# The final norm moved into the expert stage of a decoder-trunk kernel

## Chip, cores and metric

The kernel runs on one core of a Trainium2 chip. The metric is the device time of one execution in microseconds (us), lower is better. The core has TensorE (PE in the rows), VectorE (DVE), ScalarE (ACT), GpSimd (POOL) and the SyncE queue (SP), and 16 DMA engines that all queues share. Queue q1 carries what SP issues, q10 what ACT issues, q0 what POOL issues.

## What is computed

The reference is a decoder trunk on 2048 tokens of width 1024, in float32: a token mixer, a cross attention, a mixture of experts, and a last RMSNorm. The change touches the mixture and the norm:

```python
# hierarchical_moe: top-2 of 16 experts per token; the 4096 (token, expert) rows are sorted by
# expert, each expert's rows padded to blocks of 128, and every block goes through one expert
def expert_block(args):
    xb, e = args
    hid = jax.nn.silu(xb @ w_g[e]) * (xb @ w_u[e])
    return hid @ w_d[e]
...
contrib = ys[dest] * gate_s[:, None]
y = jax.ops.segment_sum(contrib, tok_s, num_segments=t_)
...
x = x + y.reshape(b_, s_, d_)
return rmsnorm(x, norm_final_g)      # x * rsqrt(mean(x*x) + 1e-6) * g
```

## The kernel before

Phases run one after another; each phase is a block with one program per engine, and a barrier of all engines lies between blocks. `route_phase` sorts the rows and writes `rows`, `outs`, `weight` (one column per block of 128 rows) and an integer `table` with, for each of the `NBLK` = 47 blocks, its expert, whether the expert changes there, and where its run began, and in column `TOTAL` the number of blocks that hold rows. With these inputs 39 blocks hold rows (624 gate/up matmuls of each kind, 16 to a block), so blocks 39 to 46 are empty.

`expert_phase` goes through all 47 blocks. TensorE, ScalarE, VectorE and SyncE use a loop of pairs of blocks (`steps`, L2130 to L2139). For block b POOL gathers 128 rows of `h4` into `exp_xg` (L2188), TensorE turns them (L2343), ScalarE and VectorE split them in two float32r parts `exp_xT` (L2243, L2291), TensorE multiplies by gate and up, ScalarE and VectorE make `exp_hid`, it is turned and multiplied by down, and the two halves of `exp_y`, times the gate, come from ScalarE (L2278) and VectorE (L2309). POOL then adds the 128 rows of `exp_y` into `x3` in DRAM with an indirect accumulating DMA, the scatter (L2209). An empty block skips its matmuls only; its rows are gathered, turned, split and scattered like others (into spare rows of `x3` behind the tokens). SyncE loads an expert's raw weights into `raw` (2 MB gate, 2 MB up, 2 MB down; L2079, L2084) when a block changes the expert; ScalarE and VectorE split them into `exp_wh` (L2253) and `exp_wl` (L2300).

What sets the order around the change is POOL's queue, first in, first out. In step b it holds: gather(b+2), the copy of the gates of b into `exp_gcol` (L2197), scatter(b-1). A gather is a wait for the turned rows of block b-2's buffer, a copy of one column of `rows` into `exp_idx` (L2185), a wait for that copy, and the DMA. A scatter is a wait until all scatters before it have landed (L2202), a copy of one column of `outs` into `exp_oidx` (L2204), waits for both halves of `exp_y`, and the DMA. Most of the 47 steps stand in a loop of pairs (L2226).

`combine_phase` (L2408) starts after the barrier behind the last scatter. It goes over 16 tiles of 128 tokens with four buffers: SyncE loads `comb_xin` from `x3` (L2427), ScalarE sums the squares (L2447), POOL adds eps and takes the power -0.5 (L2436, L2438), VectorE multiplies by that and by the gain `comb_gb` into `comb_res` (L2470), ScalarE's queue stores it (L2452). A load waits for VectorE to have read its buffer four tiles ago.

Of the kernel before, what the change touches and what calls it, by code (L numbers as in the profile page):

```python
# [44 lines left out]
NBLK = (2 * SEQ + EXPERTS * (P - 1)) // P  # L45
# [1813 lines left out]
TOTAL = 4 * NBLK  # L1859


def route_phase(nc, c, b_rg, b_re, logits, rows, outs, weight, table, preload):
# [6 lines left out]
    with ExitStack() as ctx:  # L1869
# [31 lines left out]
        with nc.Block() as block:  # L1901
# [46 lines left out]
            def _(dve):  # L1948
# [113 lines left out]
                dve.tensor_copy(table[:, TOTAL:TOTAL + 1], endb[:, EXPERTS - 1:EXPERTS])  # L2062
                dve.wait_ge(hot_used, 2 * NT // ROUND)
# [24 lines left out]
def expert_phase(nc, c, h4, w_gate, w_up, w_down, rows, outs, weight, table, x3, raw, first_in):  # L2088
# [13 lines left out]
    with ExitStack() as ctx:  # L2102
# [3 lines left out]
        idx = [sb(f"idx{u}", [P, 1], I32) for u in range(2)]  # L2106
# [4 lines left out]
        oidx = [sb(f"oidx{u}", [P, 1], I32) for u in range(2)]  # L2111
# [6 lines left out]
        gu_dma, dn_dma, gu_raw, dn_raw, idx_ok, pool_go, y_out, passed, gate_ok = (sem(n) for n in (  # L2118
            "gu_dma", "dn_dma", "gu_raw", "dn_raw", "idx_ok", "pool_go", "y_out", "passed", "gate_ok"))
        out_idx_ok, y_free = sem("out_idx_ok"), sem("y_free")  # L2120
        x_in = [sem(f"x_in{u}") for u in range(2)]

# [17 lines left out]
        with nc.Block() as block:  # L2140
            @block.sync
            def _(sp):
# [33 lines left out]

                steps(sp, step)

            @block.gpsimd
            def _(pool):  # L2180
                def gather(b, u):
# [5 lines left out]
                    pool.sem_inc(pool_go, 1)  # L2187
                    pool.indirect_dma_start(out=xg[u][:], out_offset=None, in_=h4[:, :],  # L2188
                                            in_offset=bass.IndirectOffsetOnAxis(ap=idx[u][:, 0:1], axis=0)
                                            ).then_inc(x_in[u], 16)  # L2190

                def gates(b, u):
# [4 lines left out]
                    pool.tensor_copy(gcol[u][:], weight[:, bass.ds(b, 1)]).then_inc(gate_ok, 1)  # L2197

                def scatter(b, u, first=False):

                    if not first:
# [7 lines left out]
                    pool.indirect_dma_start(out=x3[:, :], out_offset=bass.IndirectOffsetOnAxis(ap=oidx[u][:, 0:1], axis=0),  # L2209
                                            in_=y[u][:], in_offset=None, compute_op=ALU.add).then_inc(y_out, 16)  # L2210

                def step(b, u):
                    gather(b + 2, u)
                    gates(b, u)
                    scatter(b - 1, 1 - u)

                pool.sem_inc(y_free, 1)
                gather(0, 0)
                gather(1, 1)
                gather(2, 0)  # L2220
                gates(0, 0)
                gather(3, 1)
                gates(1, 1)
                scatter(0, 0, first=True)
                step(2, 0)
# [3 lines left out]
                for b in (NBLK - 2, NBLK - 1):  # L2229
                    gates(b, b % 2)  # L2230
                    scatter(b - 1, 1 - b % 2)
                scatter(NBLK - 1, (NBLK - 1) % 2)
                pool.wait_ge(y_out, 16 * NBLK)

            @block.scalar
            def _(act):
# [43 lines left out]
                steps(act, step)  # L2280

            @block.vector
            def _(dve):
# [47 lines left out]
                steps(dve, step)  # L2331

# [75 lines left out]
def combine_phase(nc, c, x3, gain, out):  # L2408

    DEPTH = 4  # L2410
    with ExitStack() as ctx:
        sb, ps, sem = alloc(nc, ctx, "comb")
        R = range(DEPTH)
        xin, res = ([sb(f"{n}{u}", [P, D]) for u in R] for n in ("xin", "res"))
        gb, sq = sb("gb", [P, D]), sb("sq", [P, DEPTH, D])
        ss, ms, rs = ([sb(f"{n}{u}", [P, 1]) for u in R] for n in ("ss", "ms", "rs"))
        g_in, ss_ok, ms_ok, rs_ok, done = (sem(n) for n in ("g_in", "ss_ok", "ms_ok", "rs_ok", "done"))
        x_in, stored = ([sem(f"{n}{u}") for u in R] for n in ("x_in", "stored"))

        with nc.Block() as block:  # L2420
            @block.sync
            def _(sp):
                for t in range(NT):
                    u = t % DEPTH
                    if t >= DEPTH:
                        sp.wait_ge(done, t - DEPTH + 1)
                    sp.dma_start(xin[u][:], x3[t * P:(t + 1) * P, :]).then_inc(x_in[u], 16)  # L2427
                    if t == 0:
                        sp.dma_start(gb[:], gain.partition_broadcast(P)).then_inc(g_in, 16)  # L2429

            @block.gpsimd
            def _(pool):
                for t in range(NT):
                    u = t % DEPTH
                    pool.wait_ge(ss_ok, t + 1)
                    pool.tensor_tensor(ms[u][:], ss[u][:], c.eps[:, 0:1], ALU.add).then_inc(ms_ok, 1)  # L2436
                    pool.wait_ge(ms_ok, t + 1)
                    pool.tensor_tensor(rs[u][:], ms[u][:], c.half[:, 0:1], ALU.pow).then_inc(rs_ok, 1)  # L2438

            @block.scalar  # L2440
            def _(act):
                def square(t):
                    u = t % DEPTH
                    act.wait_ge(x_in[u], 16 * (t // DEPTH + 1))
                    if t >= DEPTH:
                        act.wait_ge(rs_ok, t - DEPTH + 1)  # L2446
                    act.activation(sq[:, u, :], xin[u][:], ACT.Square, scale=D ** -0.5, accum_out=ss[u][:]).then_inc(ss_ok, 1)  # L2447

                def store(t):
                    u = t % DEPTH  # L2450
                    act.wait_ge(done, t + 1)
                    act.dma_start(out[t * P:(t + 1) * P, :], res[u][:]).then_inc(stored[u], 16)  # L2452

                for t in range(NT + 2):
                    if t < NT:
                        square(t)
                    if t >= 2:
                        store(t - 2)
                for u in R:
                    act.wait_ge(stored[u], 16 * (NT // DEPTH))  # L2460

            @block.vector
            def _(dve):
                dve.wait_ge(g_in, 16)
                for t in range(NT):
                    u = t % DEPTH
                    dve.wait_ge(rs_ok, t + 1)
                    if t >= DEPTH:
                        dve.wait_ge(stored[u], 16 * (t // DEPTH))  # L2469
                    dve.scalar_tensor_tensor(out=res[u][:], in0=xin[u][:], scalar=rs[u][:, 0:1], in1=gb[:],  # L2470
                                             op0=ALU.mult, op1=ALU.mult).then_inc(done, 1)


def trunk(nc, x, mem, norm_mix_g, w_in, w_gla_a2, b_gla_a, gla_norm_g, diff_norm_g, lambda_q1, lambda_k1,
# [12 lines left out]
    with ExitStack() as ctx:  # L2487
# [30 lines left out]
        with ExitStack() as cross:  # L2518
# [9 lines left out]
            table = cross.enter_context(nc.sbuf_tensor("table", [P, TOTAL + 1], I32))  # L2528
            with ExitStack() as expert:
                raw = expert.enter_context(nc.sbuf_tensor("raw", [P, RAW_COLS], F32))  # L2530
                first_in = sem("first_in")

                def load_first(sp):
                    load_gate_up(sp, raw, w_e_gate[0], w_e_up[0], 0, first_in)
                    load_down(sp, raw, w_e_down[0], 0, first_in)

                route_phase(nc, c, b_router_grp[0], b_router_exp[0], logits, rows, outs, weight, table, load_first)
                expert_phase(nc, c, h4, w_e_gate[0], w_e_up[0], w_e_down[0], rows, outs, weight, table, x3, raw, first_in)
            combine_phase(nc, c, x3, norm_final_g, out)
# [24 lines left out]
```

## Time and profile before

| what | us |
|---|---|
| median of 3 runs (2881.39 to 2891.96) | 2884.12 |
| the profiled execution, as timed | 2884.46 |
| its span in the trace | 2882.4 |
| route stage's last write to the first gather's issue | 2035.4 to 2037.5 |
| scatter of block 38, the last with rows, issued | 2763.11 |
| scatters of the 8 empty blocks issued | 2770.51 to 2821.19 |
| first load of the combine phase issued | 2832.72 |
| last VectorE instruction starts | 2877.07 |

The execution's time less its span is 2.06 us, outside of the profiled part. The times in rows count from the span's start. The whole span has TensorE busy for 87% and VectorE for 42%; those shares average over stages of different kinds, so the last 120 us are read by themselves.

### The profile page before, as it was taken

To read this page: it belongs to the slowest core of one execution; us is meant where nothing else is said; L and a number is where in the kernel's file an instruction comes from. 1 tells how busy PE (TensorE), PEld (TensorE's weight loads), DVE (VectorE), ACT (ScalarE), POOL (GpSimd) and SP (SyncE) were. 2 spreads that over 40 slices of the span, in tenths; PEclk is the share of its full clock that TensorE was granted. 3 is DMA by queue.
4 is the path that set the end of the run, shared out by engine and by line. 5 is a ranking of instruction groups with operands and counts; after the bars stand their busy time and mean duration, and the time that the engine had idled before them with its cause. 6 is when DMAs were issued, how large, how long until landed. Compare 5 with 4: busy or idle time off the path is not lost. (4 is left out here: it accounts for less than half of the span.)

```text
span 2882.4 us, 40495 instructions
## 1 busy us (share of the span) xinstructions
PE 2516.5 (87%) x14176; PEld 2099.5 (73%) x14176; DVE 1212.8 (42%) x2171; ACT 973.8 (34%) x1801; POOL 429.3 (15%) x714
## 2 busy tenths in 40 slices
PE   7999789998697988887995999995799999999950
PEld 6888688887586766556884888884688888888840
DVE  4222233333554657563211333334455554545432
ACT  4222221121553556553001222221244443434332
POOL 1000011111313132211000000000121222122232
PEclk9999899999798989998997999997799999999975
DMA  6333334443513142235534221223365776566357
GB/s 203 145 125 117 141 140 149 164 161 100 198 50 112 57 139 67 100 106 194 209 118 162 88 87 58 87 81 124 123 203 170 233 233 203 176 198 225 101 112 259
DMA packets 202276, 412.06 MB, mean 143 GB/s; under 512 B 18448, under 2 KB 96560, under 8 KB 200240
## 3 DMA queue, kind: packets, MB, share of 16 engines
q1 hardware_dynamic: 186320, 352.83, 35.1%
q0 software_dynamic: 13536, 49.29, 7.1%
q10 hardware_dynamic: 2304, 8.39, 0.7%
q8 instruction: 74, 1.21, 0.2%
q14 instruction: 42, 0.34, 0.0%
HBM read 276.77 MB, written 133.69 MB: 142 GB/s over the span
## 5 line engine op out<-in xcount | busy, mean ns | idle before, releaser
L2348 PE MATMUL exp_gups<-exp_wh,exp_xT 128*128 128x512 f32 x624 | 250.8, 402 | 4.8 <-DVE exp_wl L2300 3.5
L2349 PE MATMUL exp_gups<-exp_wl,exp_xT 128*128 128x512 f32 x624 | 247.2, 396 | 0.0
L2350 PE MATMUL exp_gups<-exp_wh,exp_xT 128*128 128x512 f32 x624 | 247.1, 396 | 0.0
L2300 DVE TENSOR_TENSOR exp_wl<-raw,exp_wh 128x1024 fp32r<-128x1024 f32 x192 | 220.9, 1220 | 20.4 <-ACT exp_wh L2253 19.3
L844 PE MATMUL mid_job<-hts,mid_w 128*128 128x256 f32 x1536 | 192.0, 283 | 18.0 <-POOLq L645 10.0
L844 PEld LDWEIGHTS mid_job<-hts,mid_w 128*128 128x128 f32 x1536 | 185.3, 190 | 21.0 <-DVE mid_w L737 10.5
L1593 PE MATMUL cross_sc<-wqk,cross_hT 128*128 128x512 f32 x768 | 185.3, 401 | 2.0 <-DVE cross_hT L1762 2.0
L445 PE MATMUL front_job<-front_w,hts 128*128 128x512 f32 x768 | 184.8, 398 | 1.8 <-DVE hts L355 1.4
L2253 ACT ACTIVATE exp_wh<-raw 128x1024 fp32r<-128x1024 f32 x192 | 185.5, 1053 | 1.4 <-issue 0.4
L1593 PE MATMUL cross_acc<-cross_wvo,cross_pT 128*128 128x512 f32 x768 | 179.5, 393 | 0.0
L1593 PEld LDWEIGHTS cross_sc<-wqk,cross_hT 128*128 128x128 f32 x768 | 145.8, 192 | 35.5 <-DVE cross_hT L1762 2.4
L445 PEld LDWEIGHTS front_job<-front_w,hts 128*128 128x128 f32 x768 | 143.8, 190 | 35.4 <-DVE hts L355 1.8
L1593 PE MATMUL out_acc<-out_w,out_oT 128*128 128x512 f32 x720 | 166.9, 391 | 0.0
L1593 PEld LDWEIGHTS cross_acc<-cross_wvo,cross_pT 128*128 128x128 f32 x768 | 143.8, 189 | 29.4
L1186 ACT ACTIVATE diff_pr<-diff_pr,diff_nmx 128x128 f32<-128x128 f32 (+15 forms) x128 | 152.5, 1191 | 8.5 <-DVE diff_nmx L1283 8.5
L1391 PE MATMUL diff_ops<-diff_v,diff_aT 128*128 128x128 f32 x1088 | 154.4, 284 | 0.0
L1593 PEld LDWEIGHTS out_acc<-out_w,out_oT 128*128 128x128 f32 x720 | 134.1, 188 | 27.2
L1283 DVE CUSTOM_DVE_ANT_0 diff_pr<-diff_sps,diff_tab,diff_nmx 128x512 f32<-128x512 f32 (+2 forms) x192 | 117.1, 647 | 73.3 <-PE diff_sps L1358 73.1
L1379 PE MATMUL diff_tps<-all_ident,diff_pr 128*128 128x128 f32 x544 | 96.7, 295 | 54.0 <-DVE diff_pr L1297 53.2
L1391 PEld LDWEIGHTS diff_ops<-diff_v,diff_aT 128*128 128x128 f32 x1088 | 141.8, 201 | 0.0
L2348 PEld LDWEIGHTS exp_gups<-exp_wh,exp_xT 128*128 128x128 f32 x624 | 117.7, 189 | 32.5 <-DVE exp_wl L2300 3.9
L2350 PEld LDWEIGHTS exp_gups<-exp_wh,exp_xT 128*128 128x128 f32 x624 | 117.6, 188 | 28.8
(309 smaller groups left out, 4392.7 us busy)
## 6 DMA issues: line engine op xcount, KB each, us to landing
raw<-in_w_e_gate SPq DMA_DIRECT2D x16, 2048.0 KB, 13.3
raw<-in_w_e_up SPq DMA_DIRECT2D x16, 2048.0 KB, 18.1
raw<-in_w_e_down SPq DMA_DIRECT2D x16, 2048.0 KB, 9.0
hl<-hts SPq DMA_DIRECT2D x8, 2048.0 KB, 10.4
hts<-hl SPq DMA_DIRECT2D x7, 2048.0 KB, 10.6
front_xin<-in_x SPq DMA_DIRECT2D x16, 512.0 KB, 5.5
hi_d<-mid_qk_hi SPq DMA_DIRECT2D x32, 256.0 KB, 3.6
lo_d<-mid_qk_lo SPq DMA_DIRECT2D x32, 256.0 KB, 4.0
```

The costliest lines, as they stand in the source:

```text
L445: last = pe.matmul(job[:, j % 4, :], hts[t // 2 % 2][:, a, k, (t % 2) * P:(t % 2 + 1) * P], w[:, b, k, col:col + 512], start=(k == 0 and a ...
L844: last = pe.matmul(job[:, (6 * n + h + h // 2) % 3, m * GT:(m + 1) * GT], w[:, a, k, cols], buffer(n)[:, b, k, :], start=(k == 0 and a == ...
L1186: act.activation(pr[w][m][:, 0:(i + 1) * P], pr[w][m][:, 0:(i + 1) * P], ACT.Exp, scale=-1.0, bias=nmx[w][:, m, chunks(i) - 1:chunks(i)], ...
L1283: dve.tensor_tensor_reduce(pr[w][m][:, cols], sps[:, 2 * ((first(n) + k) % 2) + m, 0:width(i, k)], tab[n // NT % 2][:, at:at + width(i, k) ...
L1379: last = pe.transpose(tps[:, bank[n, k], b, :], pr[n % 3][0][:, k * W + b * P:k * W + (b + 1) * P], c.ident[:])
L1391: last = pe.matmul(ops[:, n % 2, 0:DV], aT[:, g % 4, b, :], v[n // NT % 2][:, t, :], start=(t == 0), stop=(t == i))
L1593: last = pe.matmul(dst, left[:, a, k, :], right[:, b, k, cols], start=(n == 0), stop=(n == len(passes) - 1))
L2253: act.activation(wh[:, cols], raw[:, cols], ACT.Copy).then_inc(s[name], 1)
L2300: dve.tensor_tensor(wl[:, cols], raw[:, cols], wh[:, cols].bitcast(F32), ALU.subtract).then_inc(s[name], 1)
L2348: pe.matmul(dst, left[:, 0, k, :], wh[:, cols], start=first, stop=False)
L2349: pe.matmul(dst, left[:, 0, k, :], wl[:, cols], start=False, stop=False)
L2350: return pe.matmul(dst, left[:, 1, k, :], wh[:, cols], start=False, stop=last)
```

## The change

The combine phase is gone, and its work is the end of `expert_phase`. SyncE loads the gain at that phase's start. Behind its own steps it waits until the raw weights of the last change have been split and until the scatters of all blocks that hold rows have landed; then it issues 16 loads of `x3`, 12 tiles into `raw` and 4 into a new buffer `more`, and behind them 16 stores, each when its tile is normed. The number of the last change comes from a new column `LAST` of the table, one more VectorE instruction in `route_phase`. ScalarE, VectorE and POOL have the norm's instructions behind their last block; VectorE multiplies in place. ScalarE's square of tile t waits for the factor of tile t-2. POOL's program for the 47 blocks is written out without a loop; gather and scatter take their index column straight from `rows` and `outs`, so the two index copies, their semaphores and their waits are gone.

```diff
+                dve.scalar_tensor_tensor(out=table[:, LAST:LAST + 1], in0=bt[0][:, NBLK - 1:], scalar=1.0, in1=bt[3][:, NBLK - 1:],
+                                         op0=ALU.add, op1=ALU.max)
...
+                sp.dma_start(gb[:], gain.partition_broadcast(P)).then_inc(gb_in, 16)
                 steps(sp, step)
+                blocks = sp.value_load(table[0:1, TOTAL:TOTAL + 1], min_val=1, max_val=NBLK)
+                last = sp.value_load(table[0:1, LAST:LAST + 1], min_val=1, max_val=NBLK)
+                sp.wait_ge(s["gu_ok"], last * KC + 1)
+                sp.sem_inc(raw_free, 1)
+                sp.wait_ge(s["dn_ok"], last * ND + 1)
+                sp.sem_inc(raw_free, 1)
+                sp.wait_ge(y_out, blocks * 16)
+                sp.sem_inc(raw_free, 1)
+                for t in range(NT):
+                    sp.dma_start(final(t), x3[t * P:(t + 1) * P, :]).then_inc(res_in[t], 16)
+                for t in range(NT):
+                    sp.wait_ge(normed, t + 1)
+                    sp.dma_start(out[t * P:(t + 1) * P, :], final(t)).then_inc(stored, 16)
+                sp.wait_ge(stored, 16 * NT)
...
-                    pool.tensor_copy(idx[u][:], rows[:, bass.ds(b, 1)]).then_inc(idx_ok, 1)
-                    pool.wait_ge(idx_ok, b + 1)
...
-                    pool.tensor_copy(oidx[u][:], outs[:, bass.ds(b, 1)]).then_inc(out_idx_ok, 1)
-                    pool.wait_ge(out_idx_ok, b + 1)
...
-                with pool.Fori(1, (NBLK - 3) // 2) as pair:
-                    step(2 * pair + 1, 1)
-                    step(2 * pair + 2, 0)
...
+                for b in range(NBLK):
+                    if b + 2 < NBLK:
+                        gather(b + 2)
+                    gates(b)
+                    if b:
+                        scatter(b - 1)
+                scatter(NBLK - 1)
+                for t in range(NT):
+                    pool.wait_ge(ss_ok, t + 1)
+                    pool.tensor_tensor(ms[:, t:t + 1], ss[:, t:t + 1], c.eps[:, 0:1], ALU.add).then_inc(ms_ok, 1)
+                    pool.wait_ge(ms_ok, t + 1)
+                    pool.tensor_tensor(rs[:, t:t + 1], ms[:, t:t + 1], c.half[:, 0:1], ALU.pow).then_inc(rs_ok, 1)
...
+                for t in range(NT):
+                    act.wait_ge(res_in[t], 16)
+                    if t >= 2:
+                        act.wait_ge(rs_ok, t - 1)
+                    act.activation(sq[:, t % 2, :], final(t), ACT.Square, scale=D ** -0.5, accum_out=ss[:, t:t + 1]).then_inc(ss_ok, 1)
...
+                dve.wait_ge(gb_in, 16)
+                for t in range(NT):
+                    dve.wait_ge(rs_ok, t + 1)
+                    dve.scalar_tensor_tensor(out=final(t), in0=final(t), scalar=rs[:, t:t + 1], in1=gb[:],
+                                             op0=ALU.mult, op1=ALU.mult).then_inc(normed, 1)
```

Two places show the order. On POOL, at the end of the expert stage, the program before has this for one block, the second of the loop's pair; `exp_idx` and `exp_oidx` are the index columns:

```order
L2185 COPY exp_idx<-rows 128x1
L2186 REGISTER_ALU
L2188 DMA exp_xg<-h,exp_idx 128x1024
L2197 ISA
L2197 COPY exp_gcol<-weight 128x1
L2202 REGISTER_ALU
L2204 REGISTER_ALU
L2204 COPY exp_oidx<-outs 128x1
L2209 DMA x<-exp_y,exp_oidx 2176x1024
```

The changed program has this for its last block with a gather, the two behind it and the first tile of the norm:

```order
L2211 DMA exp_xg<-h,rows 128x1024
L2220 COPY exp_gcol<-weight 128x1
L2230 DMA x<-exp_y,outs 2176x1024
L2220 COPY exp_gcol<-weight 128x1
L2230 DMA x<-exp_y,outs 2176x1024
L2220 COPY exp_gcol<-weight 128x1
L2230 DMA x<-exp_y,outs 2176x1024 x2
L2245 TENSOR_TENSOR exp_ms<-exp_ss,all_eps 128x1
L2247 TENSOR_TENSOR exp_rs<-exp_ms,all_half 128x1
```

The norm's factors stand in POOL's queue right behind the last scatter, with no barrier between, and a block has one copy where it had three. On SyncE, behind the last step, the changed program ends with this (`exp_more` is the buffer of tiles 12 to 15):

```order
L2191 TENSOR_LOAD table
L2191 ISA x2
L2192 ISA
L2194 ISA
L2196 REGISTER_ALU
L2199 DMA raw<-x 128x1024 x12
L2199 DMA exp_more<-x 128x1024 x4
L2202 DMA out<-raw 128x1024 x12
L2202 DMA out<-exp_more 128x1024 x4
```

All loads are in SyncE's queue ahead of all stores; before, loads and stores were on two queues, and a load waited for its buffer.

## Rows read from the trace of the kernel before

**Rows 1.** The chain that ended last, in order of time: start us, us, what

```profile
2853.39 7.01 DMA comb_xin<-x
```

**Rows 2.** Busy time by stretch: PE, PEld, DVE, ACT, POOL, then PEclk, DMA share, GB/s

```profile
2770.00:2820.00 50.00, 15.20 (x64) 12.82 (x64) 19.05 (x29) 16.26 (x28) 18.29 (x27) 0.50 0.59 117
2833.00:2882.00 49.00, 0.00 (x0) 0.00 (x0) 20.56 (x16) 18.39 (x32) 16.07 (x32) 0.50 0.94 353
```

**Rows 3.** Timeline of POOL, last blocks: start, us, engine, line, names [idle before <-releaser]

```profile
2763.11 1.61 POOL L2209 DMA_INDIRECT x<-exp_y,exp_oidx  x1 [1.50 <-DVE exp_y L2309]
...
2786.30 0.77 POOL L2185 COPY exp_idx<-rows 128x1 int32 x1
2787.90 1.00 POOL L2188 DMA_INDIRECT exp_xg<-h,exp_idx  x1 [0.83 <-POOL exp_idx L2185]
...
2791.28 0.18 POOL L2204 COPY exp_oidx<-outs 128x1 int32 x1 [2.18 <-DMA x<-exp_y,exp_oidx]
2792.42 1.61 POOL L2209 DMA_INDIRECT x<-exp_y,exp_oidx  x1 [0.96 <-POOL exp_oidx L2204]
...
2821.19 1.57 POOL L2209 DMA_INDIRECT x<-exp_y,exp_oidx  x1 [0.82 <-POOL exp_oidx L2204]
```

**Rows 4.** Scatters by their line; the landing time of the empty blocks' eight

```profile
L2209 POOL DMA_INDIRECT x<-exp_y,exp_oidx x8: 1571/1604/1607, 2770.5 to 2821.2; - x8
...
DMA to landing us min/median/max: 5.8/5.9/6.3
```

**Rows 5.** The same for the scatters of blocks 1 and 6, then all 47

```profile
L2209 POOL DMA_INDIRECT x<-exp_y,exp_oidx x1: 1606/1606/1606, 2108.3 to 2108.3; - x1
...
DMA to landing us min/median/max: 9.7/9.7/9.7
...
L2209 POOL DMA_INDIRECT x<-exp_y,exp_oidx x1: 1607/1607/1607, 2193.2 to 2193.2; - x1
...
DMA to landing us min/median/max: 8.5/8.5/8.5
...
DMA to landing us min/median/max: 5.8/7.0/11.0
```

**Rows 6.** DMA issues of 1989 to 2012 us, then of 2106 to 2127 us: KB, us to landing

```profile
raw<-in_w_e_gate SPq DMA_DIRECT2D x1, 2048.0 KB, 9.6
...
raw<-in_w_e_gate SPq DMA_DIRECT2D x1, 2048.0 KB, 13.2
```

**Rows 7.** Timeline of VectorE and POOL in the combine phase, two pairs of tiles

```profile
2843.76 1.29 DVE L2470 SCALAR_TENSOR_TENSOR comb_res<-comb_xin,comb_rs,comb_gb 128x1024 f32<-128x1024 f32 x1 [0.71 <-POOL comb_rs L2438]
2843.96 1.49 POOL L2438 TENSOR_TENSOR comb_rs<-comb_ms,all_half 128x1 f32<-128x1 f32 x1
...
2845.48 1.28 DVE L2470 SCALAR_TENSOR_TENSOR comb_res<-comb_xin,comb_rs,comb_gb 128x1024 f32<-128x1024 f32 x1 [0.44 <-POOL comb_rs L2438]
...
2854.60 1.29 DVE L2470 SCALAR_TENSOR_TENSOR comb_res<-comb_xin,comb_rs,comb_gb 128x1024 f32<-128x1024 f32 x1 [1.24 <-POOL comb_rs L2438]
...
2856.60 1.28 DVE L2470 SCALAR_TENSOR_TENSOR comb_res<-comb_xin,comb_rs,comb_gb 128x1024 f32<-128x1024 f32 x1 [0.71 <-POOL comb_rs L2438]
```

**Rows 8.** Timeline of the first tile's factor and the last tile's product

```profile
2837.58 0.57 POOL L2438 TENSOR_TENSOR comb_rs<-comb_ms,all_half 128x1 f32<-128x1 f32 x1
...
2877.07 1.28 DVE L2470 SCALAR_TENSOR_TENSOR comb_res<-comb_xin,comb_rs,comb_gb 128x1024 f32<-128x1024 f32 x1 [0.71 <-POOL comb_rs L2438]
```

**Rows 9.** Timeline at the expert stage's start: VectorE, then POOL, then TensorE

```profile
2033.47 0.15 DVE L2062 CAST table<-route_endb 128x1 int32<-128x1 f32 x1
...
2036.35 0.19 POOL L2185 COPY exp_idx<-rows 128x1 int32<-128x1 int32 x1 [43.97 <-PEq L2336]
2037.53 1.27 POOL L2188 DMA_INDIRECT exp_xg<-h,exp_idx  x1 [0.99 <-POOL exp_idx L2185]
...
2042.01 1.97 PE L2343 MATMUL exp_xps<-all_ident,exp_xg 128*128 128x128 f32 x8 [7.56 <-DMA exp_xg<-h,exp_idx]
```

**Rows 10.** Waits of POOL from 2036 to 2762 us: who for whom, total, times, longest

```profile
POOL x L2209 <- DVE exp_y L2309: 351.8, 37, 17.1
```

More of the change, by code:

```diff
@@ L1859 @@
 TOTAL = 4 * NBLK
+LAST = TOTAL + 1
 def route_phase(nc, c, b_rg, b_re, logits, rows, outs, weight, table, preload):
@@ L2085, in load_down, with expert_phase @@
                  w_down[bass.ds(e, 1), :, :].rearrange("a (k p) n -> p (a k) n", p=P)).then_inc(done, 16)
-def expert_phase(nc, c, h4, w_gate, w_up, w_down, rows, outs, weight, table, x3, raw, first_in):
+def expert_phase(nc, c, h4, w_gate, w_up, w_down, rows, outs, weight, table, x3, raw, first_in, gain, out):
     ND = DE // P
@@ L2196, in gates, with scatter @@
                     pool.sem_inc(pool_go, 1)
-                    pool.tensor_copy(gcol[u][:], weight[:, bass.ds(b, 1)]).then_inc(gate_ok, 1)
-                def scatter(b, u, first=False):
-                    if not first:
+                    pool.tensor_copy(gcol[b % 2][:], weight[:, b:b + 1]).then_inc(gate_ok, 1)
+                def scatter(b):
+                    if b:
                         pool.wait_ge(y_out, 16 * b)
                     pool.sem_inc(y_free, 1)
-                    pool.tensor_copy(oidx[u][:], outs[:, bass.ds(b, 1)]).then_inc(out_idx_ok, 1)
-                    pool.wait_ge(out_idx_ok, b + 1)
                     pool.wait_ge(s["y_low"], upto(b))
@@ L2208, in scatter @@
                     pool.sem_inc(pool_go, 1)
[L2209 to L2215, printed above, removed]
-                pool.sem_inc(y_free, 1)
[L2218 to L2225, printed above, removed]
-                with pool.Fori(1, (NBLK - 3) // 2) as pair:
-                    step(2 * pair + 1, 1)
-                    step(2 * pair + 2, 0)
[L2229 to L2232, printed above, removed]
+                    pool.indirect_dma_start(out=x3[:, :], out_offset=bass.IndirectOffsetOnAxis(ap=outs[:, b:b + 1], axis=0),
+                                            in_=y[b % 2][:], in_offset=None, compute_op=ALU.add).then_inc(y_out, 16)
+                pool.sem_inc(y_free, 1)
+                gather(0)
+                gather(1)
+                for b in range(NBLK):
+                    if b + 2 < NBLK:
+                        gather(b + 2)
+                    gates(b)
+                    if b:
+                        scatter(b - 1)
[5 more added lines that the diff above has]
+                    pool.tensor_tensor(rs[:, t:t + 1], ms[:, t:t + 1], c.half[:, 0:1], ALU.pow).then_inc(rs_ok, 1)
                 pool.wait_ge(y_out, 16 * NBLK)
@@ L2405, in _ @@
                 steps(pe, step)
[L2408 to L2471, printed above, removed]
@@ L2527, in trunk @@
             weight = cross.enter_context(nc.sbuf_tensor("weight", [P, NBLK], F32))
-            table = cross.enter_context(nc.sbuf_tensor("table", [P, TOTAL + 1], I32))
+            table = cross.enter_context(nc.sbuf_tensor("table", [P, LAST + 1], I32))
             with ExitStack() as expert:
@@ L2537, in trunk @@
                 route_phase(nc, c, b_router_grp[0], b_router_exp[0], logits, rows, outs, weight, table, load_first)
-                expert_phase(nc, c, h4, w_e_gate[0], w_e_up[0], w_e_down[0], rows, outs, weight, table, x3, raw, first_in)
-            combine_phase(nc, c, x3, norm_final_g, out)
+                expert_phase(nc, c, h4, w_e_gate[0], w_e_up[0], w_e_down[0], rows, outs, weight, table, x3, raw, first_in,
+                             norm_final_g, out)
 _INS = ["x", "mem", "norm_mix_g", "w_in", "w_gla_a2", "b_gla_a", "gla_norm_g", "diff_norm_g", "lambda_q1",
```

27 lines of the change are left out of this document (16 added, 11 removed).

## Prediction, made before the changed kernel ran

> **What bounds the kernel now.** The change touches three places, so I read those and not the shares of the whole span: the end of the expert stage, the combine phase, and the point where the expert stage starts.
>
> The combine phase first. In the chain that ended last the long pieces are DMAs of about 7 us [rows 1]. In the stretch from 2833 to 2882 us the DMA engines are busy for 0.94 of the time at 353 GB/s, while VectorE has 20.56 us of work in 49 [rows 2]. The phase is bound by moving 16 loads and 16 stores of 0.5 MB, not by an engine.
>
> The empty blocks next. From 2770.5 to 2821.2 us eight scatters are issued [rows 4], 7.24 us apart on average ((2821.19 - 2770.5) / 7). One of them takes 7.15: 5.9 to land [rows 4], some 0.2 until POOL goes on, 0.18 for the index copy and 0.96 until the DMA starts [rows 3]. The landing of the scatter ahead, then, paces this stage. The DMA engines are busy for only 0.59 of it at 117 GB/s, TensorE for 15.20 us of 50 [rows 2]. Room for transfers is there.
>
> In the 39 blocks with rows POOL's scatter waits for VectorE's `exp_y`, 351.8 us in 37 waits [rows 10], 9.5 us a time. POOL is far ahead there, and what it saves is worth nothing.
>
> **The change part by part.** I follow the path from the scatter of block 38 at 2763.11 to the end. The execution as timed is its span plus 2.06 us (2884.46 - 2882.4), and it stands 0.34 us above the median of 2884.12.
>
> *Index copies gone, empty blocks.* The scatter of block 39 was issued at 2770.5. Per further scatter the path becomes 5.9 of landing, 0.2, and 0.85 of start-up behind a wait [rows 3, 4]: 6.95 where 7.15 to 7.24 stood. A second chain could take over: scatter, gather, turned rows, `exp_y`. Its gather gets free of the 0.77 copy [rows 3], so I leave the first as the bound. Block 39's own scatter comes 0.25 earlier. Without any disturbance block 46's is issued at 2770.25 + 7 x 6.95 = 2818.9 and done on POOL, after 1.57 [rows 3], at 2820.5. The written-out program also drops register work and the loop's branch; I price that at nothing, since POOL waits for a landing meanwhile.
>
> *Loads moved under the empty blocks.* They start when block 38's scatter lands, 2763.11 + 6.1, so about 2769.3. The 16 loads are 8.4 MB. What they do to the scatters is not in this stage's rows, but the expert stage has the like: each scatter issued 1 to 2 us behind a weight load of 4 MB lands late. There are 14 of them, 9.7 us the least, 11.0 the most [rows 5]; their mean, from the same view asked for each, is 10.1, 4.2 over the undisturbed 5.9. One in the later part of a load took 8.5 [rows 5]. How long do the loads last? At the combine phase's rate, 353 / 0.94 = 376 GB/s [rows 2], 22 us. Each scatter or gather meanwhile makes them longer: the first 2 MB of a load land after 9.6 us alone and after 13.2 with one scatter and one gather beside them [rows 6], so 1.8 to 2 us each. With two per 11 us the loads last some 36 us, to about 2806. That covers the scatters of blocks 39, 40 and 41, issued near 2770, 2781 and 2792, and a part of 42's: 3 x 4.2 + 0.9 = 13.5 us. Bounds: nothing, if the idle 0.41 of the engines takes it all, and the 22 us of the loads if they go first. I take 13.5, as the expert stage's rows are nearest. POOL is done with the last scatter at 2820.5 + 13.5 = 2834.0. By then all loads have landed.
>
> *The norm behind it.* What is late next is POOL's factor, with VectorE's product. VectorE needs 1.28 a tile, but the two engines don't overlap freely: the factor of a tile, 0.55 to 0.57 by itself [rows 8], took 1.49 when VectorE's product had started 0.2 before it, and ended only after that product [rows 7]. The distance of products is then 1.72 (2843.76 to 2845.48). Where the squares came late and eps was added during the product, it was 2.00 (2854.60 to 2856.60) [rows 7]. In the changed program all tiles are there and ScalarE is up to two tiles ahead, its squares needing 18.39 us for 16 tiles, 1.15 each [rows 2], so I take 1.72. From the last scatter: 0.95 for eps and the first factor, 15 x 1.72 = 25.8, 1.28 for the last product: 28.0. The stores need 22 us in all, less than this, so only the last one counts: 4.05, as from the end of the last product before, 2877.07 + 1.28, to the span's end [rows 8]. Together 32.1 from POOL's last scatter; before, 2882.4 - 2822.76 = 59.6. The barrier is in that difference too.
>
> The Trainium skill's page "SBUF — State Buffer", section "Who interferes with whom", says that a VectorE instruction with two inputs in SBUF and a GpSimd instruction that reads SBUF exclude each other for a whole instruction. By that rule the norm can't reach VectorE's 1.28 a tile, and the trace agrees: 1.49 for a factor of 0.55. Without the rule the sum would be 6.6 us less.
>
> *The start of the expert stage.* Everything hangs on the first gather, for which TensorE waits [rows 9]. The extra VectorE instruction costs about the 0.15 of its neighbour; the copy ahead of the gather (0.19) goes, so does up to 1.0 of wait behind it [rows 9]; and the 0.5 MB gain load now moves beside the gather, 0 to 1.3 us at 376 GB/s. Bounds -1.0 to +1.5; I take +0.4.
>
> The sum: 2834.0 + 32.1 + 0.4 = 2866.5 of span, and with 2.06 the forecast is **2868.5 us**, 15.6 below the median, 0.54%.
>
> **The rivals.**
>
> *A light load.* The later scatter of a load landed in 8.5, not 10 [rows 5], and the loads' pieces here are rows of 4 KB. With 2.6 in place of 4.2 the loads are over after three scatters: 7.8 us in place of 13.5, and 2862.8; with nothing, 2855. For it speaks the idle share of the engines; against it, that the 14 early scatters are so alike. The skill's page "DMA: Bandwidth & Descriptors", section "Queues, rings and completion order", states that an engine takes turns among queues and stays with one for a packet of about 9 to 17 descriptors. An estimate from that page: 17 rows of 4 KB at a sixteenth of 376 GB/s are 3.0 us, so a landing of at most 8.9, which is this rival's case; the 14 landings of 9.7 and more lie above it.
>
> *The pair of POOL and VectorE at 2.00.* If POOL's eps loses to the product in each tile, the norm is 15 x 0.28 = 4.2 us longer: 2872.7. For it: 2.00 is the commoner distance before. Against: there the square came late.
>
> *The loads go first.* With 16 loads queued, the scatter of block 39 could stay back until they are through: 22 us in place of 13.5, 2877.
>
> *It doesn't overlap.* SyncE's wait might pass only when all scatters have landed. Loads and stores then share the engines again, 49.7 us as from 2832.72 to the end, from 2818.9 + 5.9 = 2824.8 on: 2877. Against it: the wait's count, 39 scatters, comes from the table, which is written before the first gather [rows 9].
>
> *Slower.* Loads and scatters disturb each other through all eight empty blocks, by the landing times. Undisturbed the sum is 2855.0; slower by 0.5%, 2898.5, needs 43.5 us in eight landings, so 11.3 us each, above the longest of all 47, 11.0 [rows 5]. At 15 us each it would be 2928. The loads would have to last for 100 us, at 84 GB/s, which the rate beside weight loads (2 MB in 13.2 us) speaks against.
>
> **How the numbers follow.** A measurement of this kernel can tell about 0.5% from no change; faster by more is below 2869.7, slower by more above 2898.5. Chances: forecast (2864 to 2871) 0.50, of which 0.37 lies below 2869.7; light load 0.22; distance 2.00 0.11; loads first 0.08; no overlap 0.04; slower 0.05. That gives faster 0.59, same 0.36, slower 0.05. The range goes from the undisturbed sum to the loads going first, 2854 to 2877.
>
> **What would show it.** Right: loads of `x3` issued near 2769 and landed by 2808, the scatters of 39 to 41 landing in 9.5 to 11 us and the later ones in about 6, some 6.95 apart; POOL's last scatter done near 2834; then sixteen products 1.72 apart, a last store of 4 us, no barrier in between. Wrong: products 1.3 or 2.0 apart; squares that wait for loads; scatters landing in 6 or in over 11 with loads in flight; a first gather more than 1.5 us off; any change of TensorE's pace in the 39 blocks with rows.

## The result, and the profile after

| | before | changed |
|---|---|---|
| median of 4 runs each, us | 2883.99 | 2851.52 (2848.17 to 2853.83) |
| profiled span, us | 2882.4 | 2848.9 |

The ratio is 0.9882, with a 95% interval of 0.9866 to 0.9897. The change gains 32.5 us, 1.2%, where 15.6 were forecast; the time lies 2.5 us below the range's lower end of 2854.

The two spans, cut at three points that both have, show where it went. The first column is the issue of the first gather, the next the stretch from there to the scatter of block 38 (the last with rows), then the eight empty blocks up to the last scatter's issue, then the rest.

| us | first gather | to scatter 38 | to scatter 46 | to the end | span |
|---|---|---|---|---|---|
| before | 2037.5 | 725.6 | 58.1 | 61.2 | 2882.4 |
| changed | 2036.0 | 709.6 | 68.8 | 34.4 | 2848.9 |
| forecast for the changed | 2037.9 | 725.6 | 69.3 | 33.7 | 2866.5 |

The last two stretches came out within 1 us of the forecast. The first, the 39 blocks with rows, is 15.9 us shorter, and the prediction had it unchanged.

The empty blocks and the norm first. In the changed kernel the chain that ended last runs as follows there (start us, us, what); it answers to [rows 1]:

```profile
2752.93 11.77 DMA x<-exp_y,outs
2765.64 9.18 DMA x<-exp_y,outs
...
2793.55 6.11 DMA x<-exp_y,outs
2800.61 5.91 DMA x<-exp_y,outs
...
2814.48 1.54 POOL x L2230
2817.14 1.56 POOL exp_rs L2247
2818.94 1.49 POOL exp_rs L2247
```

The landings in this chain are long at first and about 6 us later, and behind the last scatter POOL's factor is on the chain with every tile. SyncE's queue and POOL's scatters (timelines) give the cause and the extent:

```profile
2752.05 7.88 SPq L2199 DMA_DIRECT2D raw<-x  x12
2759.97 7.01 SPq L2199 DMA_DIRECT2D exp_more<-x  x4
```

```profile
2745.67 1.60 POOL L2230 DMA_INDIRECT x<-exp_y,outs  x1 [5.51 <-issue]
...
2752.93 1.60 POOL L2230 DMA_INDIRECT x<-exp_y,outs  x1 [4.16 <-DMA x<-exp_y,outs]
...
2765.64 1.60 POOL L2230 DMA_INDIRECT x<-exp_y,outs  x1 [9.62 <-DMA x<-exp_y,outs]
...
2775.77 1.60 POOL L2230 DMA_INDIRECT x<-exp_y,outs  x1 [7.03 <-DMA x<-exp_y,outs]
...
2785.91 1.60 POOL L2230 DMA_INDIRECT x<-exp_y,outs  x1 [7.05 <-DMA x<-exp_y,outs]
...
2793.55 1.60 POOL L2230 DMA_INDIRECT x<-exp_y,outs  x1 [4.54 <-DVE exp_y L2329]
...
2814.48 1.54 POOL L2230 DMA_INDIRECT x<-exp_y,outs  x1 [5.49 <-DMA x<-exp_y,outs]
```

These answer to [rows 3]. The first load goes out when block 38's scatter lands (2745.67 + 6.3 = 2752.0), the last at 2765.9 and lands 22.5 later, at 2788.4. The scatters of blocks 39, 40 and 41 are issued and land in that time. They are followed after 12.7, 10.1 and 10.1 us by the next one, block 42's (issued at 2785.91) after 7.6; the last ones are 6.8 to 7.1 apart.

The norm, on VectorE and POOL, two tiles, answers to [rows 7]:

```profile
2818.74 1.28 DVE L2355 SCALAR_TENSOR_TENSOR raw<-raw,exp_rs,exp_gb 128x1024 f32<-128x1024 f32 x1 [0.44 <-POOL exp_rs L2247]
...
2818.94 1.49 POOL L2247 TENSOR_TENSOR exp_rs<-exp_ms,all_half 128x1 f32<-128x1 f32 x1
...
2820.47 1.28 DVE L2355 SCALAR_TENSOR_TENSOR raw<-raw,exp_rs,exp_gb 128x1024 f32<-128x1024 f32 x1 [0.44 <-POOL exp_rs L2247]
```

The products are 1.73 us apart, each factor takes 1.49 and ends behind the product. A pair like the one at 2843.76 of before is now the rule.

Now the stretch that was taken as unchanged. Busy time from 2100 to 2400 us, before and then changed (columns as in [rows 2]):

```profile
2100.00:2400.00 300.00, 300.00 (x1391) 243.85 (x1390) 162.09 (x177) 134.31 (x175) 62.40 (x84) 1.00 0.68 219
```

```profile
2100.00:2400.00 300.00, 300.00 (x1428) 249.97 (x1427) 162.54 (x179) 134.51 (x177) 53.08 (x51) 1.00 0.70 226
```

TensorE never stands idle in either, and the granted clock is 1.00 in both, the 2.4 GHz level. Yet 1428 matmuls fit where 1391 did. The groups of TensorE from 2100 to 2700 us, before and changed:

```profile
L2349 PE MATMUL exp_gups<-exp_wl,exp_xT 128*128 128x512 f32 x530 | 209.2, 395 | 0.0
```

```profile
L2374 PE MATMUL exp_gups<-exp_wl,exp_xT 128*128 128x512 f32 x543 | 211.2, 389 | 0.0
```

One matmul of 512 columns is 6 ns shorter by these means (395 and 389). (A row's mean is the time of one matmul from start to end, and neighbours overlap; the distance of their starts is what sets the pace.) From the starts in the trace the median distance of neighbours is 233 ns before and 227 changed, for gate, up and down alike, while the transposes stay at 109. The 39 blocks have 72 such matmuls each: 39 x 72 x 6 ns = 16.8 us, about the 15.9 us that the stretch lost. The source of TensorE's program is the same in both.

Nor is it another engine that gets in the way now and then. From 2090 to 2730 us no distance before is under 229 ns, and 90% are in the changed kernel. Where VectorE, ScalarE, POOL and the DMA engines all stand idle from one start to the next, it is the same (mean distances of 233.3 ns in 74 cases before, 226.7 in 81 changed).

### The profile page after: what moved, and what is told of

It reads as the page before. It is cut to its first block and busy times, and to the rows that moved or that the text cites. A ratio compares the mean times of both kernels' runs of the same rounds, so it can differ in the third digit from the quotient of the medians.

```text
span 2848.9 us, 39989 instructions
## 1 busy us (share of the span) xinstructions
PE 2499.6 (88%) x14176; PEld 2100.4 (74%) x14176; DVE 1211.8 (43%) x2172; ACT 972.9 (34%) x1801; POOL 414.9 (15%) x620
## 3 DMA queue, kind: packets, MB, share of 16 engines
q0 software_dynamic: 13536, 49.29, 7.1%
## 5 line engine op out<-in xcount | busy, mean ns | idle before, releaser
L2373 PE MATMUL exp_gups<-exp_wh,exp_xT 128*128 128x512 f32 x624 | 247.6, 397 | 4.7 <-DVE exp_wl L2320 3.5
L2375 PE MATMUL exp_gups<-exp_wh,exp_xT 128*128 128x512 f32 x624 | 244.2, 391 | 0.0
L2230 POOL DMA_INDIRECT x<-exp_y,outs x47 | 76.1, 1619 | 602.8 <-DVE exp_y L2329 511.7
L1593 PEld LDWEIGHTS out_acc<-out_w,out_oT 128*128 128x128 f32 x720 | 134.1, 188 | 27.2
L2373 PEld LDWEIGHTS exp_gups<-exp_wh,exp_xT 128*128 128x128 f32 x624 | 117.9, 189 | 28.4 <-DVE exp_wl L2320 3.9
## 6 DMA issues: line engine op xcount, KB each, us to landing
hts<-hl SPq DMA_DIRECT2D x7, 2048.0 KB, 10.1
```

Source lines behind the costliest of these rows:

```text
L1593: last = pe.matmul(dst, left[:, a, k, :], right[:, b, k, cols], start=(n == 0), stop=(n == len(passes) - 1))
L2373: pe.matmul(dst, left[:, 0, k, :], wh[:, cols], start=first, stop=False)
L2375: return pe.matmul(dst, left[:, 1, k, :], wh[:, cols], start=False, stop=last)
```

## Experiments

Two theories stood after this. POOL's program, which is the one thing in those blocks that the change meant to alter, could have slowed TensorE (theory B). Or the tiles' addresses (theory A): the change drops two one-column index tiles that were allocated ahead of the turned rows `exp_xT`. The split weights `exp_wh` and `exp_wl` lie where they were, but the turned rows begin 64 bytes further down in each partition, and the hidden rows `exp_hT` and all between likewise. Below, the stationary tile of a product is the 128x128 one, a piece of the turned or hidden rows (its PEld rows are LDWEIGHTS of 128x128); the moving side is the 512 columns of split weights.

**Addresses of before, in the changed kernel.**

```diff
+        idx = [sb(f"idx{u}", [P, 1], I32) for u in range(2)]
         xT = sb("xT", [P, 2, KC, P], F32R)
```

> The changed kernel with one addition: two unused one-column tiles are allocated ahead of the turned rows, so that the turned rows, the hidden rows and the result tiles start at the addresses that they had before the change, 64 bytes further up. Nothing else differs, POOL's program stays written out. In the changed kernel the matmuls of 512 columns in the expert stage follow each other 227 ns apart, before it was 233. Theory A (place of the tiles in the on-chip memory): the distance goes back to 233 ns, 39 blocks x 72 matmuls x 6 ns = 17 us, so the time is about 2868 us. Theory B (POOL's loop, its register work and its two index copies per block slowed TensorE): 227 ns stay, 2851.5 us.

Measured: 2867.98 us, ratio 0.9947 (0.9927 to 0.9968). The distance is 233 ns again, the stretch to scatter 38 is 726.0 us.

**Addresses of after, in the kernel before.**

```diff
-        idx = [sb(f"idx{u}", [P, 1], I32) for u in range(2)]
...
-        oidx = [sb(f"oidx{u}", [P, 1], I32) for u in range(2)]
         gcol = [sb(f"gcol{u}", [P, 1]) for u in range(2)]
+        idx = [sb(f"idx{u}", [P, 1], I32) for u in range(2)]
+        oidx = [sb(f"oidx{u}", [P, 1], I32) for u in range(2)]
```

> The kernel before with one edit: the four index tiles are allocated behind all other tiles of the expert stage, so that the turned rows and all behind them start where they do in the changed kernel. POOL's loop and its copies stay. Theory A (place): 227 ns per matmul of 512 columns, about 2867 us. Theory B (POOL's program): 233 ns and 2884 us as before.

Measured: 2870.04 us, ratio 0.9956 (0.9940 to 0.9973), 227 ns, 708.8 us to scatter 38. With POOL's loop and copies in place, moving four index tiles of four bytes per partition, two of them from ahead of the turned rows, gives 14.0 us by the medians (2883.99 - 2870.04), 43% of what the change gives.

**POOL written out alone.**

```diff
-                    pool.tensor_copy(idx[u][:], rows[:, bass.ds(b, 1)]).then_inc(idx_ok, 1)
-                    pool.wait_ge(idx_ok, b + 1)
...
-                with pool.Fori(1, (NBLK - 3) // 2) as pair:
...
+                for b in range(NBLK):
```

> The kernel before with POOL's program of the expert stage written out as in the changed kernel, index columns taken straight from the tables; the index tiles stay allocated though unused, so every address is as before, and the combine phase stays. Theory A (place): 233 ns per matmul; only the 8 empty blocks gain 0.3 us each and the start up to 1.5 us, so 2880 to 2882 us. Theory B (POOL's program): 227 ns, about 2864 us.

Measured: 2883.66 us, ratio 1.0001 (0.9991 to 1.0010), 233 ns. Theory B is out. The same window in the three runs, in this order (the first is the changed kernel at the old addresses, then the kernel before at the new ones, then POOL alone):

```profile
2100.00:2400.00 300.00, 300.00 (x1389) 243.81 (x1389) 160.95 (x176) 133.14 (x173) 52.50 (x51) 1.00 0.69 219
```

```profile
2100.00:2400.00 300.00, 300.00 (x1428) 250.09 (x1427) 163.64 (x179) 135.50 (x177) 62.57 (x85) 1.00 0.69 222
```

```profile
2100.00:2400.00 300.00, 300.00 (x1391) 243.79 (x1390) 163.89 (x178) 136.13 (x177) 52.52 (x51) 1.00 0.67 217
```

The count of matmuls goes with the addresses (1389 and 1391 against 1428), while POOL's 51 or 85 instructions go with its program. POOL alone gains nothing where 2880 to 2882 us was expected: its empty blocks take 50.2 us from scatter 39 to 46 where before took 50.7. Five of those seven scatters wait for VectorE's `exp_y` and one for ScalarE's, the second chain that the prediction had left aside.

**Which tile, and its own address or the pair's?** Four more runs of the changed kernel have an unused tile of some bytes ahead of one of the tiles.

```diff
+        skip = sb("skip", [P, 16])
         hT = sb("hT", [P, 2, ND, P], F32R)
```

> The changed kernel with an unused tile of 64 bytes per partition ahead of the turned hidden rows (the stationary side of the down product) alone; the turned rows (the stationary side of gate and up) stay. Theory A1 (the address of the stationary tile sets the matmul's distance): gate and up stay at 227 ns, down goes to 233 ns; 39 x 24 x 6 ns = 5.6 us, about 2857 us. Rival A2 (another tile that moved, such as the silu, hidden or result tiles, collides with the engines' work): all of them stay at 227, or all go to 233.

```diff
+        skip = sb("skip", [P, 16])
         wh, wl = sb("wh", [P, ALL], F32R), sb("wl", [P, ALL], F32R)
```

> The changed kernel with the same 64 bytes ahead of the split weights, so that the weights (moving side) and all tiles behind them, turned rows and hidden rows too, lie 64 bytes further up; the distance of stationary and moving tile is that of the changed kernel, while the stationary tiles stand at the addresses of the kernel before. Theory R (what counts is how the two tiles lie to each other): 227 ns, 2851 us. Theory S (the stationary tile's own address counts): 233 ns, 2868 us.

```diff
+        skip = sb("skip", [P, 8])
         xT = sb("xT", [P, 2, KC, P], F32R)
```

> The changed kernel with 32 bytes ahead of the turned rows, so they and all behind them, but not the weights, lie 32 bytes further up. If it is the address in units of 64 bytes that counts, then 227 or 233 ns as one of the two known places; a third value would say that the grain is 32 bytes. No more than 17 us either way: 2851 to 2870 us.

```diff
+        skip = sb("skip", [P, 32])
         xT = sb("xT", [P, 2, KC, P], F32R)
```

> The changed kernel with 128 bytes ahead of the turned rows, so they and all behind them, but not the weights, lie 128 bytes further up. If the pattern repeats every 128 bytes (the changed kernel's place is 96 behind a multiple of 128, the place before 32 behind one): 227 ns and 2851 us. If only the exact distance of the changed kernel is good, or the pattern is longer: 233 ns, 2868 us.

With the hidden rows alone moved, the groups of TensorE show gate and up as in the changed kernel and down slower:

```profile
L2374 PE MATMUL exp_gups<-exp_wh,exp_xT 128*128 128x512 f32 x543 | 214.7, 395 | 0.0
...
L2374 PE MATMUL exp_yps<-exp_wh,exp_hT 128*128 128x512 f32 x266 | 108.0, 406 | 0.0
```

Gate and up stay at 227 ns (mean 395 like the 395 of the changed kernel's same line), down is at 233 to 234 (406, where the changed kernel has 400). So the place of the product's own stationary tile matters, A1: gate and up don't mind that the tiles behind the hidden rows moved too. With weights and stationary tiles shifted together by 64 bytes the distance stays at 227: the stationary tile's own address doesn't count, what does is how far it lies from tiles that moved with it, theory R. The gather buffers `exp_xg` keep their distance from the weights in all these runs, so the runs alone don't tell the two apart; that it is the weights rests on the products reading nothing else. With 32 and 128 bytes it is 232 to 234.

**How long is the pattern?** The same edit with 64 and 128 columns of 4 bytes.

> The changed kernel with 256 bytes ahead of the turned rows. 32, 64 and 128 bytes all gave 232 to 233 ns per matmul, a common shift of both sides by 64 gave 227. If the pattern of stationary against moving tile repeats after 256 bytes: 227 ns and about 2851 us; if after 512 or more: 232 to 233 ns, about 2865 us.

> The changed kernel with 512 bytes ahead of the turned rows. If the pattern repeats after 512 bytes or less: 227 ns and about 2851 us; otherwise 232 to 233 ns.

Both show 227 ns. All the placements together, with the shift of the stationary tiles against the weights, counted from the changed kernel:

| run | shift, bytes | distance, ns | to scatter 38, us | time, us |
|---|---|---|---|---|
| changed | 0 | 227 | 709.6 | 2851.5 |
| both sides up by 64 | 0 | 227 | 711.0 | 2855.2 (one run) |
| 256 | 256 | 227 | 709.6 | 2847.5 (one run) |
| 512 | 512 | 227 | 709.4 | 2849.2 (one run) |
| hidden rows only | 0 and 64 | 227 and 233 to 234 | 714.6 | 2856.5 (one run) |
| 128 | 128 | 232 | 724.5 | 2863.0 (one run) |
| 32 | 32 | 232 to 234 | 725.7 | 2865.1 (one run) |
| old addresses | 64 | 233 | 726.0 | 2868.0 |

Times of one run each don't carry much; the distances and the stretch do. The window from 2100 to 2400 us in the runs with both sides up by 64, with 32, 128 and 256 bytes:

```profile
2100.00:2400.00 300.00, 300.00 (x1424) 249.71 (x1423) 165.34 (x180) 138.41 (x180) 52.39 (x51) 1.00 0.68 220
2100.00:2400.00 300.00, 300.00 (x1393) 244.70 (x1392) 159.74 (x174) 132.20 (x173) 52.46 (x51) 1.00 0.69 220
2100.00:2400.00 300.00, 300.00 (x1397) 245.33 (x1396) 159.84 (x175) 132.52 (x173) 52.50 (x51) 1.00 0.68 220
2100.00:2400.00 300.00, 300.00 (x1427) 250.02 (x1427) 161.39 (x178) 133.19 (x175) 53.48 (x52) 1.00 0.70 227
```

In the changed kernel the turned rows begin 106496 bytes behind `exp_wh` (two weight tiles of 12288 columns and two gather buffers of 1024, of 4 bytes each), 416 times 256. The shifts by 256 and 512 are as good, 32, 64 and 128 are not. What in the memory or in TensorE makes this so isn't settled by these runs.

**No overlap.**

```diff
-                sp.wait_ge(y_out, blocks * 16)
+                sp.wait_ge(y_out, NBLK * 16)
```

> The changed kernel with one edit: SyncE's loads of the norm wait for the scatters of all 47 blocks in place of the 39 with rows, so they start after the last landing and overlap with nothing of the empty blocks. My prediction priced the disturbance of the empty blocks' scatters at 13.5 us: without it the last scatter should be issued 13 us earlier than in the changed kernel, near 2801.5, and the eight landings should all be near 6. The norm then has loads and stores on the engines together. Theory: 49.7 us from there as in the phase before, about 2808 + 50 = 2858 of span, 2860 us. Rival: with 16 buffers in place of four it is faster, 42 us for 16.8 MB at 400 GB/s, 2853 us; then the overlap of the change is worth next to nothing.

Measured: 2860.07 us, ratio 0.9921 (0.9904 to 0.9937). From scatter 39 to 46 it takes 49.3 us where the changed kernel takes 61.6: the disturbance is 12.3 us. From the last scatter's issue to the end it takes 51.4 in place of 34.4. Its waits from 2800 us on (who for whom, total, times, longest) say why:

```profile
DVE raw L2355 <- POOL exp_rs L2247: 24.1, 12, 18.5
ACT exp_sq L2300 <- DMA raw<-x: 18.0, 3, 16.4
```

ScalarE now waits 16.4 us for the first rows, from its last block on. Overlap is worth 16.9 - 12.3 = 4.7 us by the traces (51.35 - 34.42 less 61.55 - 49.29), 8.5 by the medians; of that difference 3.1 us are the later start of that run's expert stage. The 2860 us expected came out to the microsecond, but not from its parts: the last scatter went out at 2805.2 and not at 2801.5. Of the 32.5 us that the change gains, 16.5 are the addresses' (2867.98 - 2851.52; 15.9 by the traces). The other 16.0 (2883.99 - 2867.98) are 4.7 to 8.5 of overlap and 7.5 to 11.3 that come without it.

**Half of the loads early.**

```diff
                 for t in range(NT):
+                    if t == NT // 2:
+                        sp.wait_ge(y_out, NBLK * 16)
                     sp.dma_start(final(t), x3[t * P:(t + 1) * P, :]).then_inc(res_in[t], 16)
```

> The changed kernel with its first 8 loads as they are and the last 8 only when the scatters of all blocks have landed. The disturbance of the empty blocks' scatters came to 12.3 us for 16 loads. Theory (it is shared engines, in proportion to what is moved): 6 us of it go, and the last 8 loads, 11 us, lie under the first 8 products of 1.73 us each, so about 2846 us. Rival (the later loads beside the stores make squares late, as in the run with all loads late, 49.8 us from the last scatter to the end in place of 32.9): half of that difference comes back, 8 us, so 2853 us.

Measured: 2855.85 us, ratio 0.9899 (0.9882 to 0.9915). From scatter 39 to 46: 56.1 us, so 6.8 of disturbance in place of 12.3, 55% of it with half of the bytes. From the last scatter to the end: 41.2 in place of 34.4, so the 5.4 won are given back with 1.4 more. The stores by their line, in the changed kernel and in this one:

```profile
L2202 SPq DMA_DIRECT2D out<-exp_more x4: 332/332/333, 2839.0 to 2844.2; - x4
...
DMA to landing us min/median/max: 2.6/2.6/3.5
```

```profile
L2204 SPq DMA_DIRECT2D out<-exp_more x4: 332/332/333, 2838.8 to 2844.0; - x4
...
DMA to landing us min/median/max: 9.8/12.1/14.3
```

They are issued at the same times and land some 10 us later. The late loads left a backlog. SyncE issued them from 2820.3 to 2824.0, ahead of the first store, which goes out at 2824.01 where the changed kernel has it at 2818.33; then loads and stores share the engines. What these moved, in 40 slices, from 2816 to 2849 us in the changed kernel and from 2820 to 2856 in this one (GB/s):

```profile
GB/s 79 25 199 223 233 412 417 318 407 228 377 258 343 293 303 333 268 367 223 407 194 407 184 407 199 402 189 402 199 412 189 397 238 367 268 328 308 0 0 0
```

```profile
GB/s 0 137 405 423 264 296 373 396 405 423 405 314 250 364 419 414 428 423 414 423 419 423 410 428 414 423 410 432 414 428 423 414 419 423 423 410 287 5 0 0
```

In the changed kernel the rate falls to about 200 between stores; here it stays at 410 to 432 from about 2833 to 2852 us. The theory's 2846 us was wrong: it let the late loads pass for free under the products. The rival (half of the difference comes back) is near, 6.7 us from the last scatter to the end where 8 were expected, though not because squares came late: the products are 1.73 apart here too. In the time, 5.3 us more are that run's later first gather (2041.4 against 2036.0).

**Factors for four tiles at once.** A version that should beat both. VectorE waits for the factor at every fourth tile only.

```diff
-                for t in range(NT):
-                    pool.wait_ge(ss_ok, t + 1)
-                    pool.tensor_tensor(ms[:, t:t + 1], ss[:, t:t + 1], c.eps[:, 0:1], ALU.add).then_inc(ms_ok, 1)
+                for g in range(NT // 4):
+                    part = slice(4 * g, 4 * g + 4)
+                    pool.wait_ge(ss_ok, 4 * g + 4)
+                    pool.tensor_tensor(ms[:, part], ss[:, part], c.eps[:], ALU.add).then_inc(ms_ok, 1)
+                    pool.wait_ge(ms_ok, g + 1)
+                    pool.tensor_tensor(rs[:, part], ms[:, part], c.half[:], ALU.pow).then_inc(rs_ok, 1)
...
-                        act.wait_ge(rs_ok, t - 1)
+                        act.wait_ge(ss_ok, t - 1)
...
-                    dve.wait_ge(rs_ok, t + 1)
+                    if t % 4 == 0:
+                        dve.wait_ge(rs_ok, t // 4 + 1)
```

> A version meant to beat both: the changed kernel, but POOL works out the norm's factors for four tiles in one pair of instructions, and ScalarE's squares wait for each other alone and not for POOL. In the changed kernel the products are 1.73 us apart, 0.44 of which VectorE waits for POOL's factor that VectorE itself held up. Theory (the pair of POOL and VectorE sets the norm's pace): products 1.28 to 1.3 us apart, 15 x 0.44 = 6.6 us less, 2845 us. Rival (stores of 0.5 MB per 1.28 us reach the limit of the DMA engines, 1.3 to 1.4 us each): 2846 to 2847 us. If squares that now wait for nothing become the bound, 1.15 each from 2807, no difference to the theory.

Measured: 2844.19 us (2838.97 to 2847.01), ratio 0.9859 (0.9843 to 0.9875). The timeline of VectorE has the sixteen products in two rows with no idle time between:

```profile
2817.22 14.44 DVE L2357 SCALAR_TENSOR_TENSOR raw<-raw,exp_rs,exp_gb 128x1024 f32<-128x1024 f32 x12 [9.93 <-POOL exp_rs L2248]
2831.57 4.87 DVE L2357 SCALAR_TENSOR_TENSOR exp_more<-exp_more,exp_rs,exp_gb 128x1024 f32<-128x1024 f32 x4
```

That is 19.2 us for 16, 1.20 each, where the changed kernel takes 27.2 (2817.01 to 2844.19), so the products gain 8.0, more than the 6.6 expected. Not all of it arrives: from the last scatter's issue to the end it takes 28.3 in place of 34.4, 6.1 less. The first product starts 0.5 us later behind that scatter, and the last store lands 6.1 us behind the last product in place of 4.7. From 2826 to 2834 us the DMA engines are busy all the time at 407 GB/s, where the changed kernel has 0.77 and 315, so theory and rival both hold in part: the factors are off the path, and the stores now begin to set the end. The gain over the changed kernel is 6.1 us by the traces; the two intervals of the ratio overlap a little, so of the difference in medians (7.3 us) only the trace's part is shown.

## Why the prediction was wrong

**The step that failed** is "POOL is far ahead there, and what it saves is worth nothing", with the sum behind it that let the 39 blocks with rows stand as they were. POOL's savings there are indeed worth nothing (1.0001 for POOL alone). But the step looked at who waits for whom, and not at where the tiles lie. TensorE's instructions were the same; the places of their operands were not. Dropping the index tiles moved the stationary tiles by 64 bytes against the weights, and that was 15.9 us of the 17.6 between the forecast span and the measured one (2866.5 and 2848.9). The rest is 1.9 of an earlier first gather and 0.5 less in the empty blocks, with 0.7 more behind them. The changed kernel at the old addresses took 2868.0 us where 2868.5 was forecast; its four runs go from 2861 to 2873, so that they agree to half a microsecond is luck, that they agree within a few is not. The text did name "any change of TensorE's pace in the 39 blocks with rows" as what would show it wrong, but gave it no price, no rival and no place in the range.

**Point by point, for the rest.**

- *Empty blocks undisturbed*, 6.95 us per scatter: 7.04 without loads (49.3 / 7). The second chain, through `exp_y`, takes turns with the landing; setting it aside cost 0.6 us over seven.
- *Disturbance by the loads*, 13.5: 12.3. Landings of 11.8, 9.2 and 9.2 where 10.1 each were taken from the weight loads' 14 cases: their sum fits (30.2 against 30.3), no single one does. Block 42's scatter landed undisturbed (6.0); what was late there was the gather ahead, issued at 2777.67 and landed after 9.80 us, which held `exp_y` up. The loads lasted from 2752.05 to 2788.4, 36.3 us against 36 (where 22 us of loads and two transfers of 1.8 to 2 us per 11 come to 33 to 35). Reading the price from the expert stage's like case held in the sum. The light load (7.8) is out. The Trainium skill's page "DMA: Bandwidth & Descriptors", section "Queues, rings and completion order", had been turned into an estimate of at most 8.9 for a landing; all three landings lie above it.
- *The loads go first*, 22: the scatter of block 39, issued 0.9 us behind the first load, landed after 11.8 us at 2764.7, while the last load landed at 2788.4. It did not occur.
- *The norm*, 1.72 per tile and 32.1 from POOL's last scatter: 1.73 and 32.9. The rival of 2.00 did not occur. The Trainium skill's page "SBUF — State Buffer", section "Who interferes with whom", has VectorE with two inputs in SBUF and a reading GpSimd exclude each other. The trace agrees: 1.49 us for a factor of 0.55 beside a product (1.56 for the first such). The batch of four, which takes the factors off the path, gained 6.1 us where the sum without that wait had said 6.6; the two are near by offsetting parts, as said there. The stores landed in 2.6 and the last, with its issue, closed the span 4.7 behind the last product, not 4.05.
- *The start*, +0.4: the first gather came 1.5 us earlier than before, but over the fourteen profiled kernels it is issued anywhere from 2033.7 to 2041.4, with no relation to the gain load or the copies that these show. The term is smaller than this scatter.
- *No overlap*: a time 8.5 us above the forecast's was given to it; the run came out 8.5 above the changed kernel. That the two agree is luck. By the traces overlap was worth 4.7 us: behind the last scatter's issue it took 51.4 us where the price has 55.6 (5.9 + 49.7), and 3.1 us of the 8.5 are a later start of the expert stage. As a course of events it did not occur in the changed kernel, whose first load goes out at 2752.05.
- *Slower*: nothing in the runs points to it.

The range, 2854 to 2877, was built from the known terms' bounds and would have held the time of this change at the old addresses.

## What to carry to other kernels

A change that adds or drops a tile moves every tile behind it, and the place of a matmul's stationary tile against its moving tile can be worth more than the edit. Compare the addresses of the busiest operands before and after, and in a kernel bound by TensorE look at the distance of neighbouring matmuls, not at its busy share, which was 100% in either placement. The price of transfers laid under a stage can be read from another stage of the same kernel where the same kinds of transfers already meet; here that price ate 12.3 of the 16.9 us that the overlap saves, and a small factor batched by four tiles (6.1) was worth about as much as the overlap (4.7 to 8.5).

## What the runs showed of the hardware that I had not expected

- Float32r matmuls of 512 columns followed each other at 227 ns where the stationary tile lay a multiple of 256 bytes from the weights (four placements), and at 232 to 234 ns where it was off by 32, 64 or 128 bytes (233 also in the kernel before), at a granted clock of 1.00 in both, and with all other engines and the DMA idle too. Transposes of 128 columns stayed at 109 ns. It makes 2.2% of the stretch to scatter 38 (15.9 of 725.6).
- Plain loads held up the scatters (indirect accumulating DMAs) about in proportion to the bytes loaded, in the two cases that there are: 12.3 us for 8.4 MB, 6.8 for 4.2 MB.
- Without waits between them VectorE's products of 1024 columns with two inputs took 1.20 us each, where the profile gives 1.28 for one alone. At that pace their stores of 0.5 MB kept the DMA engines busy without a pause, at 407 GB/s.
